# A gated recurrence with ScalarE's functions grouped in three runs a channel group in place of five

**Trace summary.** How to read it: one execution, slowest core, us unless ns; L and a number is a source line. 1 busy time by engine, 2 the same in 40 slices (tenths; PEclk the granted TensorE clock), 3 DMA queues, 4 the chain that set the end, 5 groups by cost and what they waited for, 6 DMA issues and landing times.

```text
span 2048.8 us, 27142 instructions; the slowest of 8 cores (2026.6 to 2048.8 us)
## 1 busy us (share of the span) xinstructions
PE 1847.7 (90%) x9024; PEld 830.0 (41%) x9024; DVE 1502.0 (73%) x1505; ACT 1258.1 (61%) x1299; POOL 391.4 (19%) x584
## 2 busy tenths in 40 slices
PE   5676499999999999999996758999989999999998
PEld 2322244443444444444542223444344444444443
DVE  3789868776978898844546996788687988986322
ACT  4699799997444444413438988999935444443110
POOL 4400301232211111102330012023231111110100
PEclk9887799999999999999998878999999999999987
DMA  9200100021945565547560001000274554452332
GB/s 238 36 1 0 31 1 1 1 42 47 272 72 53 58 62 56 53 98 207 155 111 26 0 1 32 1 1 1 42 216 145 62 62 52 57 62 47 123 103 82
DMA packets 134967, 138.85 MB, mean 68 GB/s; under 512 B 97840, under 2 KB 104752, under 8 KB 134832
## 3 DMA queue, kind: packets, MB, share of 16 engines
q0 software_dynamic: 109728, 47.07, 20.5%
q1 hardware_dynamic: 25104, 90.05, 13.7%
HBM read 148.50 MB, written 33.55 MB: 89 GB/s over the span
## 4 chain that ended last, share of the span: by engine, by line
PE 75%; issue 6%; ACT 6%; DVE 6%; DMA 3%; POOL 2%; DVEq 0%; SPq 0%; ACTq 0%; POOLq 0%
PE ps L692 30%; PE ps L708 13%; PE ps L623 11%; PE ps L640 11%; PE ps L526 3%; PE ps L514 2%; DVE h1t L1294 2%; DMA w_in_f<-w_in 1%; PE ps L549 1%; DMA xt<-x 1%; PE ps L484 1%; ACT ra L923 1%; ACT a L945 1%; DMA hr<-out 1%; PE ps L606 1%
## 5 line engine op out<-in xcount | busy, mean ns | idle before, releaser
L692 PE MATMUL ps<-hnT,wupb 128*128 128x512 bf16 x2816 | 608.8, 379 | 2.7 <-ACT hnT L985 2.7
L975 ACT ACTIVATE PT<-ps 128x1536 bf16<-128x1536 f32 x342 | 467.4, 1475 | 15.5 <-PE ps L623 11.2
L692 PEld LDWEIGHTS ps<-hnT,wupb 128*128 128x128 bf16 x2816 | 275.2, 98 | 333.9 <-issue 3.0
L994 ACT ACTIVATE acc<-ps,CST 128x1024 f32<-128x1024 f32 x176 | 211.3, 1200 | 265.7 <-PE ps L692 265.7
L623 PE MATMUL ps<-QT,KT 96*128 96x512 bf16 x1024 | 279.5, 381 | 6.2 <-DVE KT L1240 4.5
L640 PE MATMUL ps<-PT,VA 128*128 128x512 bf16 x1024 | 279.2, 381 | 0.0
L1316 DVE SCALAR_TENSOR_TENSOR acc<-ps,CST,acc 128x1023 f32<-128x1023 f32 (+1 forms) x176 | 225.3, 1280 | 51.8 <-ACT acc L994 47.2
L1320 DVE SCALAR_TENSOR_TENSOR acc<-ps,CST,acc 128x1023 f32<-128x1023 f32 (+1 forms) x176 | 225.9, 1283 | 19.1 <-DVE acc L1316 0.9
L1251 DVE RECIPROCAL rden<-yo_a 64x256 f32<-64x256 f32 x128 | 220.9, 1737 | 7.1
L1039 ACT ACTIVATE ysq<-yo 128x1024 bf16<-128x1024 f32 x32 | 33.8, 1056 | 217.7 <-DVE yo L1340 217.7
L1619 POOL DMA_DIRECT2D wupb<-w_up x88 | 78.0, 894 | 467.0 <-PE ps L692 418.7
(11 more groups left out here) (165 smaller groups left out, 2311.8 us busy)
## 6 DMA issues: line engine op xcount, KB each, us to landing
wupb<-w_up POOLq DMA_DIRECT2D x88, 256.0 KB, 6.1
xt<-x SPq DMA_DIRECT2D x32, 512.0 KB, 8.4
xr<-x SPq DMA_DIRECT2D x32, 512.0 KB, 7.0
out<-h1t SPq DMA_DIRECT2D x32, 512.0 KB, 4.3
hr<-out SPq DMA_DIRECT2D x32, 512.0 KB, 5.5
out<-yo SPq DMA_DIRECT2D x32, 512.0 KB, 3.3
wdbA<-w_down POOLq DMA_DIRECT2D x22, 256.0 KB, 7.6
wdbB<-w_down POOLq DMA_DIRECT2D x18, 256.0 KB, 7.6
```

The costliest lines, as they stand in the source:

```text
L692: i = e.matmul(bank(part * 4 + t), wupb[j % 2][:, k, part * 128:(part + 1) * 128], hnT[:, k, t * 512:(t + 1) * 512], start=k == 0, stop=k ...
L975: e.activation(out=PT[u % 3][:, 0:n, :], in_=PS[:, 3 * (u % 2):3 * (u % 2) + n, :], func=AF.Exp).then_inc(*EXPD.tick(s, u))
L994: i = e.activation(out=acc[part][:, hf * HT:(hf + 1) * HT].rearrange("p (a b) -> p a b", a=2), in_=PS[:, part * 4 + hf * 2:part * 4 + hf * ...
```

**Old kernel.**

| | us |
|---|---|
| time, median of 3 runs (range) | 2039.9 (2037.4 to 2042.83) |
| the profiled execution's own time | 2050.12 |
| its span, slowest core (all cores) | 2048.8 (2026.6 to 2048.8) |
| TensorE busy | 1847.7 (90%) |
| VectorE busy | 1502.0 (73%) |
| ScalarE busy | 1258.1 (61%) |
| GpSimd busy | 391.4 (19%) |

**Task.**

```python
# one encoder layer: h = x + mixer(rms_norm(x)); h = h + conv_glu_ffn(rms_norm(h)); final rms_norm
# mixer: proj = xn @ w_in, then a recurrence (512 channels, two directions) beside attention (8 heads)
xc = depthwise_conv(lru_x, lru_conv_w, lru_conv_b, LRU_CONV_LEFT)        # 4 taps
def rg_lru(xc, w_a, b_a, w_x, b_x, lam, reverse):
    ...
    r = jax.nn.sigmoid(jnp.einsum('bshi,hij->bshj', xh, w_a) + b_a)
    i = jax.nn.sigmoid(jnp.einsum('bshi,hij->bshj', xh, w_x) + b_x)
    log_a = -LRU_C * r * jax.nn.softplus(-lam)
    a = jnp.exp(log_a)
    u = jnp.sqrt(-jnp.expm1(2.0 * log_a)) * (i * xf)
    _, h = lax.associative_scan(_lru_combine, (a, u), axis=1, reverse=reverse)
    return h
y_lru = jax.nn.gelu(lru_g) * (rg_lru(..., reverse=False) + rg_lru(..., reverse=True))
```

**Patch.** Order of the instructions in the recurrence.

On ScalarE the exponentials of a group's pair 1 move behind the start of the next group, ahead of its tanh, and its roots move to the roots of the next group's pair 0; gelu follows the roots; both tap 2 instructions move in among pair 1's tanh. On VectorE the scans of a group's pair 1 and its output move into the next iteration, ahead of the taps, and the next group's pair 0 scans behind the taps. Group 3's pair 1 keeps its place at the end. The small activation that loaded the exp table ahead of each group stays in group 0 of the first sequence and ahead of attention. No arithmetic is changed.

```diff
             def table_for_exp(s, at):
                 if (s, at) != (0, 0):
-                    e.wait_ge(*TBL.at(*((s, at - 1) if at > 0 else (s - 1, 4))))
+                    e.wait_ge(*TBL.at(*((s, 0) if at > 0 else (s - 1, 4))))
@@ ScalarE
                 for c in range(4):
-                    if early(s, c, 0):
-                        lru_exp(s, c, 0, 0)
-                        lru_exp(s, c, 0, 1)
-                        lru_sqrt(s, c, 0)
-                        for t in range(4):
-                            gelu(s, c, t)
-                    else:
-                        table_for_exp(s, c)
+                    if c > 0:
+                        lru_exp(s, c - 1, 1, 0)
+                        lru_exp(s, c - 1, 1, 1)
+                    if c == 0 and s == 0:
+                        table_for_exp(s, 0)
+                    if not early(s, c, 0):
                         lru_tanh(s, c, 0, 0)
                         lru_tanh(s, c, 0, 1)
-                        lru_exp(s, c, 0, 0)
-                        lru_exp(s, c, 0, 1)
-                        for t in range(4):
-                            gelu(s, c, t)
-                        lru_sqrt(s, c, 0)
+                    lru_exp(s, c, 0, 0)
+                    lru_exp(s, c, 0, 1)
+                    if c > 0:
+                        lru_sqrt(s, c - 1, 1)
+                    lru_sqrt(s, c, 0)
+                    for t in range(4):
+                        gelu(s, c, t)
                     lru_tanh(s, c, 1, 0)
+                    if c + 1 < 4:
+                        lru_tap2(s, c + 1, 0)
                     lru_tanh(s, c, 1, 1)
                     if c + 1 < 4:
-                        lru_tap2(s, c + 1, 0)
-                    lru_exp(s, c, 1, 0)
-                    if c + 1 < 4:
                         lru_tap2(s, c + 1, 1)
-                    lru_exp(s, c, 1, 1)
-                    lru_sqrt(s, c, 1)
+                lru_exp(s, 3, 1, 0)
+                lru_exp(s, 3, 1, 1)
+                lru_sqrt(s, 3, 1)
@@ VectorE
                 for c in range(4):
-                    lru_scan(s, c, 0, 0)
-                    lru_scan(s, c, 0, 1)
+                    if c > 0:
+                        lru_scan(s, c - 1, 1, 0)
+                        lru_scan(s, c - 1, 1, 1)
+                        lru_out(s, c - 1)
+                    else:
+                        lru_scan(s, 0, 0, 0)
+                        lru_scan(s, 0, 0, 1)
                     if c + 1 < 4:
                         for n in range(3):
                             lru_tap(s, c + 1, 0, n)
...
+                    if c > 0:
+                        lru_scan(s, c, 0, 0)
+                        lru_scan(s, c, 0, 1)
                     lru_ix(s, c, 1, 0)
                     lru_ix(s, c, 1, 1)
-                    if c == 3:
-                        q_rope(s, 0)
-                        q_rope(s, 1)
-                    lru_scan(s, c, 1, 0)
-                    if c == 3:
-                        q_rope(s, 2)
-                    lru_scan(s, c, 1, 1)
                     if c + 1 < 4:
                         lru_ix(s, c + 1, 0, 0)
                         lru_ix(s, c + 1, 0, 1)
-                    else:
-                        q_rope(s, 3)
-                    lru_out(s, c)
+                q_rope(s, 0)
+                q_rope(s, 1)
+                lru_scan(s, 3, 1, 0)
+                q_rope(s, 2)
+                lru_scan(s, 3, 1, 1)
+                q_rope(s, 3)
+                lru_out(s, 3)
```

**Outcome.** Change in run time: +1.4%.

| | before | after |
|---|---|---|
| time, us, median | 2038.65 | 2070.7 |
| ratio (95% interval) | | 1.0145 (1.0117 to 1.0173) |
| span of the slowest core / mean of the 8 spans, profiled execution | 2048.8 / 2035.7 | 2066.9 / 2057.4 |
| ScalarE busy, us | 1258.1 | 1242.5 |

The change made the kernel slower by about 30 us; the forecast was 2048 us.

A forecast was written before the change was run, and what follows sets the result against it. The recurrence was taken as bound by a 34.1 us ring through ScalarE and VectorE, unchanged in middle groups; attention 4.6 us later in each sequence gave about 2039.9 + 9 = 2049, less a possible microsecond: 2048 us, range 2038 to 2056.

The forecast's parts named there:

- ScalarE's saved table loads bring nothing in the middle groups: Recurrence: ScalarE loses two 1.28 us table loads a group, yet a middle group's period stays at about 34 us.
- a ring through both engines: Recurrence, ScalarE and VectorE, one tanh to the next group's: 11.4 + 7.2 + 4.8 + 9.2 + 1.5 = 34.1 us, the period of before.
- The next tanh waits about 1.5 more for its gate matmuls: End of the ring: after VectorE's taps and casts, the next group's tanh waits about 1.5 us for gate matmuls.
- the held work delays the last scans, 4.6 us a sequence: Group 3, VectorE: last scans begin at 229.3 us instead of 224.7, so attention starts 4.6 us later in each sequence.
- the first group gains about 1 us: Group 0 of the recurrence: about 1 us shorter, in the first sequence perhaps another microsecond.
- The strongest way to the other side: Recurrence: three groups a sequence gain up to 2.5 us each, giving 2034 us; faster by over 0.3% had chance 0.12.
- The rival, late `u`: Follow-up theory, not in the forecast: TensorE makes `u` later and more slowly, so tap 2 and taps come late; no chance given.

**Why the prediction was wrong.**

The prediction had the direction (slower) and not the size: 9 us and 2048 where 22 to 30 us and 2070.7 were measured. The main cause of the loss is a wait that the forecast left out: a group's first tanh waits until VectorE has scanned the tiles that it overwrites, and with these scans behind the taps that wait ends last. It cost 14.3 us in all. Point by point:

**That ScalarE's saved table loads bring nothing in the middle groups: right.** It argued that the period is a ring through both engines: tanh and exponentials, the held root, the held scans, the output, the next taps, the gate matmuls, 34.1 us, which is the period of before. With the one wait taken away that it had overlooked, the middle groups took 34.3 and 34.6 us, although ScalarE had twelve loads less in all (15.6 us less busy). Its terms come out there one by one: 11.6 us to the held pair's product (forecast 11.4), 12.1 for the held scans and the output (12.0), 9.5 for the taps and casts (9.2), 1.5 to the next tanh (1.5).

**"The next tanh waits about 1.5 more for its gate matmuls": wrong, and the main cause of the miss.** A group's first tanh also waits until the scans of the group before have left its tiles. Before the change these scans stood ahead of the next group's taps, so that the wait had ended long before (11.5 us in group 1 of the first sequence); after it they stand behind the taps. In the trace of after, the tanh that should follow the taps and casts at 1.5 us follows them at 3.8, and the second one waits another 1.4. Next to the run without this wait that is some 3.5 us at each of four boundaries, into groups 2 and 3 of each sequence. With tiles of its own for every other group's first pair, groups 1 and 2 went from 37.0 and 37.8 us to 34.6 and 34.6 in the second sequence, and in both sequences together the recurrence gave back 14.3 us. The order of VectorE alone, put into the kernel before, brought the same wait (6.5 us in the second sequence) and 13.7 us. So this wait, on tiles rather than on data, is the largest part of what was lost.

**That the held work delays the last scans, 4.6 us a sequence: right in mechanism, somewhat small.** Without the tile wait the last scans begin 34.6 us behind group 3's first tanh, as its terms have it (34.5), and the last stretch is still 67.0 us long where it was 61.5, so the held work costs 5.5, 11 in all, not 9. Part of the difference is that the forecast let group 3 start at 194.8 us, where it started at 195.24 before the change. With group 2's pair no longer held over, the last stretch fell from 68.1 to 62.2.

**That the first group gains about 1 us: too small.** It gained 1.3 us in the first sequence and 3.3 in the second. There ScalarE went from the first tanh of the second pair to group 1's first tanh in 16.9 us where it had taken 20.3: the second pair's roots and the table loads on both sides of them no longer stand ahead of group 1.

**The strongest way to the other side, the taps overlapping the gate matmuls so that ScalarE's order sets the period: it didn't happen.** After the change ScalarE waited 9.2 us for scans in the second sequence's recurrence and 10.0 for `u`.

Together: 14.3 of tile wait and 13.0 in the last stretches without it (6.4 and 6.6 more a sequence, the small rest of groups 1 and 2 among them), less 4.6 in group 0, is 22.7 us. The first measurement was 30, its repeat 22. The executions differ in their cores: with some at a granted clock of 0.936 to 0.940 they took 2068.3 to 2072.0 us, and the two with all cores at 0.944 or above took 2062.0 and 2063.5, about 23 over the kernel before. So the rest of the 30 goes with the clock of single cores; whether the new order brings such cores about wasn't tested.

The rival, late `u`, looked good in the list of waits: ScalarE waited 10.0 us for it where it had waited 1.2. But the wait was as long (10.7 us) in the run with more tanh tiles, in which the period was back at 34.6. It lies beside the ring in the second sequence: VectorE is still busy with the held scans and the output when `u` comes. Its timeline has the taps straight behind the output there, with no idle time before them. Only on the cores at the lower clock was it otherwise: there the taps waited 2.0 us for tap 2, and group 2 of the first sequence took 39.8 us in place of 37.9.

The Trainium skill, "ScalarE: Activation LUTs", section "Table sets: the hidden batching unit", advises to batch activation calls by set: all exponentials, then all roots. The trace agrees that this saves loads (12 of 1.28 us), and here it lengthened the kernel all the same, by 22 to 30 us, since ScalarE isn't alone in the ring: what is batched is also what holds tiles and what the next engine waits for. The Trainium skill, "Perfetto Trace Analysis", section "Optimization Strategy", says that the same gap coming back on an engine can mean there isn't room for the next tile. The 3.2 us in front of the first tanh of groups 2 and 3 were such a gap, and with two more pairs of tiles 0.8 and 1.0 us of it were left, spent on the gate matmuls.

**What to carry to other kernels.**

When an instruction is moved behind others on its engine, look up who waits for it, not only for its result but for the tile that it frees: a wait that never showed in the profile, because it had always ended early, is the first to appear. Write down the new ring with every wait of its first instruction, and check the scans, copies and stores that release its output tiles. Work that is held over from one iteration to the next has to be paid at the last one, where nothing is left to hide it behind.

**What the runs showed of the hardware.**

A tanh right behind gelu needed no table load, where one behind the roots did: the tanh line had eight loads before the change, and has one after it. ScalarE, first sequence, changed kernel:

```profile
107.10 2.19 ACT L945 ACTIVATE a<-a,SMALL 128x1024 f32<-128x1024 f32 x2
109.31 1.28 ACT L891 ACT_TABLE_LOAD   x1
110.60 2.06 ACT L891 ACTIVATE yTl<-ps 128x512 bf16<-128x512 f32 x4
112.52 1.14 ACT L923 ACTIVATE ra<-ps,SMALL 128x1024 f32<-128x1024 f32 x1
```

The load for the exponentials then came later, at 122.28 us, while `u` and the taps were still being made. A switch cost these 1.28 us and no more: the roots end at 109.29, the load starts at 109.31, and gelu 1.29 us behind the start of the load. The Trainium skill, "ScalarE: Activation LUTs", section "What ACT_TABLE_LOAD costs", has 1283 ns for the load, which the trace matches, and about 2.66 us with a drain, which doesn't show here. So the twelve loads were worth 15 us at most, not 32.

TensorE makes `u` for a group in two halves of 16 matmuls, and these took very different times. Before the change the first half came right behind other matmuls, and the second behind waits; after it the first half comes behind 6.30 us without work, and the second right behind other matmuls:

```profile
1167.21 3.62 PE L514 MATMUL ps<-xnT,w_in_f 128*128 128x512 bf16 x16
...
1174.71 5.30 PE L514 MATMUL ps<-xnT,w_in_f 128*128 128x512 bf16 x16
```

```profile
1193.52 5.24 PE L514 MATMUL ps<-xnT,w_in_f 128*128 128x512 bf16 x16 [6.30 <-ACT yTl L891]
...
1199.46 3.62 PE L514 MATMUL ps<-xnT,w_in_f 128*128 128x512 bf16 x16
```

So both kernels have a fast and a slow half, and what changed is that the slow one is now the first, for which tap 2 waits first. That this is part of tap 2's longer wait is argued and not tried. The mean granted clock of group 2 in the second sequence was 0.77 after the change, and 0.80 in the run with tanh tiles of their own, where tap 2 waited as long and the period was back at 34.6 us.
